# Post-norm residual in a hybrid decoder layer: weight product ahead of the root, update in one VectorE instruction, gate copies one tile ahead

## The diff under test

GpSimd no longer updates H; it keeps the roots, the masks and its DMA. VectorE's `wscale` becomes `gained`, which multiplies by the weight alone and waits for the sum of squares only where the sum reads the same banks, and a new `resid` on VectorE, which multiplies by the root and adds to H in one instruction. The two are placed at new points of VectorE's stream: one step apart in attention, the product ahead of the evacuation `mput` for output tiles 12 to 15, the update of a block's last feed-forward tile inside the next block's squares, and the update of a gate tile one tile later than its product. ScalarE's bf16 copy of H for the gate's transposes moves from ahead of the sigmoid of its own round to behind the sigmoid of the round before.

```diff
-                def resid(v, src):          # GpSimd
-                    kind, t = v
-                    pl.wait_ge(s_tm, HUN[v])
...
-                    pl.tensor_tensor(H[:, t, :], H[:, t, :], src, ALU.add).then_inc(s_hu, 1)
...
                     root()
-                    resid(("g", t), TG[t % 2])
...
-                        pe.wait_ge(s_tm, {0: 16, 1: 15}[t] if t < 2 else 16 + t - 1)
+                        v = ("w", 15 - t) if t < 2 else ("f", t - 2)
+                        pe.wait_ge(s_tm, HUN[v])
...
+                def bcopy(t):
+                    act.wait_ge(s_hu, HUN[("f", t)])
+                    act.wait_ge(s_gr, t - 1)
+                    act.copy(HB[t % 2], H[:, t, :]).then_inc(s_hb, 1)
+
+                bcopy(2)
                 for t in range(16):
-                    if t < 14:
-                        act.wait_ge(s_hu, HUN[("f", t + 2)])
-                        act.wait_ge(s_gr, t + 1)
-                        act.copy(HB[t % 2], H[:, t + 2, :]).then_inc(s_hb, 1)
                     act.wait_ge(s_g, t + 1)
...
                     act.activation(GT[t % 2]..., PS[:, b:b + 2, :], AF.Sigmoid).then_inc(s_sg, 1)
+                    if t < 13:
+                        bcopy(t + 3)
                     act.wait_ge(s_pr, t + 1)
                     sumsq(("g", t), EB[t % 2])
...
-                def wscale(v, b, dst, src=None):
-                    n, h = NIX[v], HUN[v]
-                    dve.wait_ge(s_rv, n + 1)
+                def gained(v, b, dst, src=None):
+                    h = HUN[v]
+                    if src is None:
+                        dve.wait_ge(s_va, NIX[v] + 1)
...
-                    dve.scalar_tensor_tensor(dst, PS[:, b:b + 2, :] if src is None else src,
-                                             RV[:, n:n + 1], GB, ALU.mult, ALU.mult).then_inc(s_tm, 1)
+                    dve.tensor_tensor(dst, PS[:, b:b + 2, :] if src is None else src,
+                                      GB, ALU.mult).then_inc(s_tm, 1)
+
+                def resid(v, src):
+                    n, (kind, t) = NIX[v], v
+                    dve.wait_ge(s_rv, n + 1)
+                    dve.wait_ge(s_tm, HUN[v])
+                    if kind == "w":
+                        dve.wait_ge(d_h[t // 4], 64)
+                    dve.scalar_tensor_tensor(H[:, t, :], src, RV[:, n:n + 1], H[:, t, :], ALU.mult, ALU.add).then_inc(s_hu, 1)
...
+                    if k - 2 in P.wo_at:
+                        resid(("w", P.jobs[P.wo_at[k - 2]][1]), TMP)
                     if k - 1 in P.wo_at:
-                        wscale(("w", P.jobs[P.wo_at[k - 1]][1]), 6, TMP)
+                        gained(("w", P.jobs[P.wo_at[k - 1]][1]), 6, TMP)
...
                 for t in range(4):
                     hnorm(t)
-                    if t in (1, 2):
-                        wscale(("w", 11 + t), WT_BANK[t - 1], TMP)
+                    if t in (1, 3):
+                        resid(("w", 12 + t // 2), TMP)
+                    if t != 2:
+                        tt = (12, 13, 0, 14)[t]
+                        gained(("w", tt), WT_BANK[tt - 12], TMP)
                     mput(t)
-                wscale(("w", 14), WT_BANK[2], TMP)
-                wscale(("w", 15), WT_BANK[3], TMP)
+                resid(("w", 14), TMP)
+                gained(("w", 15), WT_BANK[3], TMP)
                 for T in range(4):
                     for f in range(32):
+                        if f == 2:
+                            resid(("f", 4 * T - 1) if T else ("w", 15), TMP)
                         dve.wait_ge(s_rl, 32 * T + f + 1)
                         dve.tensor_tensor(U[:, f, :], U[:, f, :], U[:, f, :], ALU.mult).then_inc(s_u, 1)
-                        if f == 4 and T > 0:
-                            wscale(("f", 4 * T - 1), F2_BANK[(4 * T - 1) % 2], TMP)
                     for i in range(4):
                         t = 4 * T + i
                         if T < 3:
                             hnorm(t + 4)
                             mput(t + 4)
                         elif i >= 2:
                             hput(i - 2)
+                        gained(("f", t), F2_BANK[t % 2], TMP)
                         if i < 3 or T == 3:
-                            wscale(("f", t), F2_BANK[t % 2], TMP)
+                            resid(("f", t), TMP)
                 for t in range(16):
...
                     if t > 0:
-                        wscale(("g", t - 1), 0, TG[(t - 1) % 2], EB[(t - 1) % 2])
-                wscale(("g", 15), 0, TG[1], EB[1])
+                        resid(("g", t - 1), TG[(t - 1) % 2])
+                    dve.wait_ge(s_pr, t + 1)
+                    gained(("g", t), 0, TG[t % 2], EB[t % 2])
+                resid(("g", 15), TG[1])
```

More of the change, by code:

```diff
@@ L484, in root @@
                     nni += 1
-                def resid(v, src):
-                    kind, t = v
-                    pl.wait_ge(s_tm, HUN[v])
[L489 to L494, removed]
-                    pl.tensor_tensor(H[:, t, :], H[:, t, :], src, ALU.add).then_inc(s_hu, 1)
                 nwo = 0
@@ L519, in _ @@
                         root()
-                    if k - 1 in P.wo_at:
-                        resid(("w", P.jobs[P.wo_at[k - 1]][1]), TMP)
                 for i in range(4):
@@ L525, in _ @@
                     root()
-                    resid(("w", t), TMP)
                 for T in range(4):
@@ L531, in _ @@
                         root()
-                        resid(("f", 4 * T + i), TMP)
                     if T == 2:
@@ L1023, in wscale @@
                         dve.wait_ge(s_hu, h - lag)
[L1024 to L1027, removed]
+                    dve.tensor_tensor(dst.rearrange("p (b x) -> p b x", b=2),
+                                      PS[:, b:b + 2, :] if src is None else src.rearrange("p (b x) -> p b x", b=2),
+                                      GB.rearrange("p (b x) -> p b x", b=2), ALU.mult).then_inc(s_tm, 1)
+                def resid(v, src):
[5 more added lines that the diff above has]
+                    dve.scalar_tensor_tensor(H[:, t, :], src, RV[:, n:n + 1], H[:, t, :], ALU.mult, ALU.add).then_inc(s_hu, 1)
                 def hnorm(t):
@@ L1198, in _ @@
                         dve.wait_ge(s_tm, HUN[("g", t - 2)])
+                        dve.wait_ge(s_va, NIX[("g", t - 2)] + 1)
                     dve.tensor_tensor(EB[t % 2].rearrange("p (b x) -> p b x", b=2), PS[:, 4:6, :],
```

## What the kernel has to compute

```python
def rms_norm(x, g):
    y = x * lax.rsqrt(jnp.mean(x * x, axis=-1, keepdims=True) + 1e-6)
    return y * g

# x: (8, 2048, 1024) float32, one layer
a = rms_norm(h, g_attn_pre)
z = a @ w_in                      # 8 FoX heads, 8 sliding-window heads of 64
mix = concat(fox(z), swa(z)) @ w_out
h = h + rms_norm(mix, g_attn_post)
m = rms_norm(h, g_ff_pre)
y = jnp.square(jax.nn.relu(m @ w_ff1)) @ w_ff2       # width 4096
h = h + rms_norm(y, g_ff_post)
gate = jax.nn.sigmoid(h @ w_ple_gate)
e = (p @ w_ple) * gate                                # p: 256 wide
h = h + rms_norm(e, g_ple_post)
```

## Baseline

| what | value |
|---|---|
| time, median of 3 | 1097.97 us (1097.27 to 1101.08) |
| the profiled execution's own time | 1101.28 us |
| its span on the slowest core | 1099.8 us |
| TensorE busy | 904.5 us (82%) |
| VectorE, ScalarE, GpSimd busy | 374.9, 411.8, 202.5 us |
| L1024, product by root and weight, VectorE | 1283 ns each (32 of them, from PSUM) |
| L495, residual add, GpSimd | 2363 ns (32), 2350 ns (16) |
| 380 to 514 us, end of attention | TensorE busy 94.10 us, granted clock 0.86 |
| 514 to 537 us, output tiles 12 to 15 | TensorE busy 18.32 us, clock 0.90 |
| 537 to 1004 us, feed-forward | TensorE busy 451.23 us, clock 1.00 |
| 1004 to 1099 us, gate stage | TensorE busy 73.11 us, clock 0.95 |
| 380 to 540 us, transposes (L609) waiting for the product L1024 | 10.3 us, 3 times |
| gate stage, one tile, from one L1199 to the next (1038.43 to 1043.79 us) | 5.36 us, TensorE idle 0.43 to 0.44 of it before the transposes |

### Profiler output for the unedited kernel

How to read it: one execution, slowest core, us unless ns; L and a number is a source line. 1 busy time by engine, 2 the same in 40 slices (tenths; PEclk the granted TensorE clock), 3 DMA queues, 4 the chain that set the end, 5 groups by cost and what they waited for, 6 DMA issues and landing times.

```text
span 1099.8 us, 15915 instructions; the slowest of 8 cores (1085.4 to 1099.8 us)
## 1 busy us (share of the span) xinstructions
PE 904.5 (82%) x5498; PEld 436.7 (40%) x5596; DVE 374.9 (34%) x645; ACT 411.8 (37%) x657; POOL 202.5 (18%) x275
## 2 busy tenths in 40 slices
PE   1348886977888777676899899998999999999994
PEld 0124443533444333333344444444444444444441
DVE  0214454646535342334622213212222122112553
ACT  2003454574656665664232113310331123213553
POOL 1000011010000032324400211012101210123555
PEclk9969998999989888888999999999999999999997
DMA  9960579999900840105643004400341023501222
GB/s 174 145 185 11 142 105 129 153 136 133 138 21 21 206 178 3 57 1 181 260 154 115 1 1 153 153 1 1 115 153 39 0 77 115 108 8 39 96 105 107
DMA packets 17661, 107.76 MB, mean 98 GB/s; under 512 B 2448, under 2 KB 2576, under 8 KB 10160
## 3 DMA queue, kind: packets, MB, share of 16 engines
q1 hardware_dynamic: 14464, 79.45, 21.8%
q0 software_dynamic: 3120, 27.28, 18.4%
HBM read 125.55 MB, written 25.23 MB: 137 GB/s over the span
## 4 chain that ended last, share of the span: by engine, by line
PE 60%; DVE 11%; POOL 8%; issue 8%; DMA 7%; ACT 3%; another core or an unknown queue 2%; POOLq 0%; DVEq 0%; SPq 0%; ACTq 0%
PE ps L548 58%; POOL MH L495 5%; DMA MW<-rscr 4%; DMA MC<-gT 3%; POOL MC L483 2%; DVE MW L1064 2%; DVE MU L1024 2%; DVE MX L1024 2%; DVE MU L1157 2%; PE ps L609 1%; DVE MX L1035 1%; POOL MC L481 1%; PE ps L709 1%; ACT MU L850 1%
## 5 line engine op out<-in xcount | busy, mean ns | idle before, releaser
L548 PE MATMUL ps<-MW,MU 128*128 128x65 bf16 (+1 forms) x2337 | 299.2, 276 | 33.4 <-DVE MU L1109 13.4
L548 PE MATMUL ps<-MO 128*128 128x512 bf16 x1287 | 284.6, 379 | 1.3
L548 PEld LDWEIGHTS ps<-MW,MU 128*128 128x128 bf16 x2360 | 162.0, 100 | 191.0 <-issue 58.6
L548 PEld LDWEIGHTS ps<-MO 128*128 128x128 bf16 x1312 | 128.0, 98 | 153.0
L919 ACT ACTIVATE MU<-ps 128x512 bf16<-128x512 f32 x128 | 76.4, 597 | 183.1 <-PE ps L548 182.7
L1182 DVE TENSOR_TENSOR MU<-MU 128x512 bf16<-128x512 bf16 x128 | 58.7, 459 | 176.4 <-ACT MU L919 176.2
L548 PE MATMUL ps<-MU,MH 128*128 128x512 bf16 x395 | 102.1, 407 | 18.9 <-DVE MC L980 7.3
L1024 DVE SCALAR_TENSOR_TENSOR MX<-ps,MC,MX 128x1024 f32<-128x1024 f32 x32 | 41.1, 1283 | 193.5 <-POOL MC L483 193.5
L864 ACT ACTIVATE MX<-ps 128x1024 bf16<-128x1024 f32 x32 | 32.7, 1021 | 196.2 <-PE ps L548 196.2
L481 POOL TENSOR_TENSOR MC<-MC 128x1 f32<-128x1 f32 x64 | 13.2, 207 | 413.9 <-ACT MX L864 413.9
L505 POOL TENSOR_SCALAR_AFFINE_SELECT MW<-MW 128x256 f32<-128x256 f32 x64 | 26.7, 421 | 336.8 <-DVE MW L1064 336.7
(11 more groups left out here) (100 smaller groups left out, 617.1 us busy)
## 6 DMA issues: line engine op xcount, KB each, us to landing
MO<-w1scr SPq DMA_DIRECT2D x32, 1024.0 KB, 5.2
w1scr<-w_ff POOLq DMA_DIRECT2D x8, 1024.0 KB, 17.3
MW<-rscr SPq DMA_DIRECT2D x16, 512.0 KB, 9.9
w2scr<-w_ff POOLq DMA_DIRECT2D x8, 1024.0 KB, 37.4
MH<-xh SPq DMA_DIRECT2D x16, 512.0 KB, 18.5
MW<-w2scr SPq DMA_DIRECT2D x4, 2048.0 KB, 18.3
y<-MH SPq DMA_DIRECT2D x16, 512.0 KB, 2.6
MH<-xs SPq DMA_DIRECT2D x3, 2048.0 KB, 34.0
```

The source lines that it names most:

```text
L548: return pe.matmul(out, lhsT, rhs, start=start, stop=stop, skip_group_check=True)
```

## On the chip

Faster: a run takes 3.1% less time than it did.

The changed kernel took 1063.54 us (median; 1062.10 to 1067.04) beside 1097.62 us (1096.42 to 1101.08) for the kernel before: ratio 0.9688, 95% interval 0.9668 to 0.9708, 34.1 us less.

What follows compares the result with a forecast made beforehand. The prediction took TensorE to bound the kernel. Its terms summed as 1098 - 13.5 - 6 - 6 - 4 + 1, about 1069.5 us, with a range of 1063 to 1078.

Steps and rivals of the forecast that it cites:

- Feed-forward: Second feed-forward product: nine TensorE waits before a transpose, for roots behind GpSimd's residual add, would go; 13.5 us off.
- Gate stage, per tile: Gate stage: TensorE's 6.9 us wait for the bf16 copy would go with the copy one tile ahead; 6 us off.
- VectorE's load: Gate stage: VectorE would get 4.4 us of work per tile, below the 4.9 us that TensorE needs.
- The end: Last tile: only the root and one 1.3 us VectorE instruction would follow the sum; 6 us off.
- Woven output tiles: Last part of attention: shorter bank waits and masks not queuing behind adds, against twelve more VectorE instructions; 4 us off.
- Output tiles 12 to 15: Output tiles 12 to 15: the product now stands ahead of a transpose's evacuation; 1 us on.
- The way to a slower kernel: Feed-forward: busier TensorE loses clock, 1.00 to 0.93, giving up 35 us, for about 1104 us; slower given 0.03.

## Review

### Why the prediction was right, and where it was too small

The forecast was 1069.5 us with a range of 1063 to 1078; the kernel took 1063.54, inside it near its lower end. The gain was 34.1 us where 28.5 were added up. Part of this is luck. The changed stages together lost 37.2 us; had the medians moved by as much, the time would have been 1060.4 us, outside the range. Why the medians moved less is not shown; attention before the first output tile, which the change does not touch, differs by 11 to 14 us from core to core, and the slowest core sets the time.

**Main cause.** TensorE bounds the kernel, and three places where it stood still behind another engine's stream are gone or shorter. They carry the stages' 37 us: 14.9 in the feed-forward, 14.8 in the gate stage, 8.6 in the woven output tiles, less 1.1 in output tiles 12 to 15. In the feed-forward and the gate stage the awaited result stood in line behind work that TensorE did not wait for; in the woven tiles VectorE's whole stream stood still for a root that the product did not need (about 3 of the 8.6 us there are TensorE's clock, as told below). (The stages are means of eight cores in one execution of each kernel, whose own times differ by 38.6 us, 1101.28 to 1062.69; the medians differ by 34.1.)

**Feed-forward: forecast 13.5 us off, measured 14.9.** The step said that nine waits before a transpose come from roots that GpSimd takes only after its 2.35 us residual add. That is shown. With nothing changed in the kernel before but the order of root and add on GpSimd, in the feed-forward alone, the stage went from 466.1 to 451.2 us, the full change's value, with the add still there. With the product held behind the root again in the full change, the stage stayed at 451.2 us. So in this stage neither the fused update on VectorE nor the earlier product is needed; GpSimd's queue was the whole cause. The listed waits sum to 13.5 us; the stage lost 14.9, for TensorE's recorded busy time fell too, from 452.7 to 451.2 us. So each of the nine stops cost about 0.16 us beyond its listed wait; what makes up this part is not shown. The forecast that the tile would be ready about 2 us before TensorE reaches the transpose was a little high: it was 1.3.

**Gate stage, per tile: forecast 6 us off, measured 9.1.** The step said that TensorE waits for a bf16 copy behind the sum of squares on ScalarE. Moving the copies alone in the kernel before brought the tile from 5.36 to 4.76 us and the stage from 95.0 to 87.3 us; the full change without that move had a tile of 5.43 us and a stage of 89.9 us, and the 13 waits for the copy were back (7.5 us). The size was short because I took TensorE's own need as 5.36 less the 0.44 idle, 4.9 us; it is 4.76, at the same granted clock of 1.00. A stop costs more than its listed wait here too: 13 waits of 6.9 us in all and 9.1 us gained, and with the copies put back 7.5 us of waits and 9.7 us lost, 0.17 us beyond each wait both times, as in the feed-forward. VectorE's load was sized right, 4.40 us measured against 4.4. The 9.1 are the stage's 14.8 less the 5.7 of the end.

**The end: forecast 6 us off, measured 5.7.** The step said that the last root queues behind the add of the tile before, on GpSimd, and that only the root and one VectorE instruction would be left. From the start of the last gate product to the end of the span it took 14.85 us before and 9.15 after. With the copies alone moved in the kernel before it took 15.8 us, and with the copies alone put back in the changed kernel 9.1, so this part is owed to the adds leaving GpSimd.

**Woven output tiles: forecast 4 us off, measured 8.6. This is the term that was mis-sized most.** I counted 1.1 us at each of three waits for a bank, and a little for masks that no longer queue on GpSimd. The bank waits did fall from 10.3 to 7.0 us, 1.1 each. What I missed is that VectorE itself stood waiting for the root in the old order, so every attention instruction behind the product came later: the waits for the score additions fell from 4.7 to 2.9 us and that for the last normalisation from 4.2 to 2.8. With the product held behind the root in the full change, the woven part took 128.7 us and the waits were 10.1, 6.5 and 3.9 us. With these twelve tiles on the old path it took 127.8. So the earlier product gives 9.5 us and the extra update on VectorE takes 0.9 back; whatever the masks gave, which I had on the gain side, is inside this 0.9 and was not measured by itself.

Part of the 8.6 us is the clock. Stretches of the woven part, in the changed kernel on cores 3 and 6, then in the kernel before on core 3 (length, busy us of TensorE, weight loads, VectorE, ScalarE, GpSimd, with instructions; then granted clock, DMA share, GB/s):

```profile
381.70:497.80 116.10, 86.44 (x752) 43.15 (x748) 55.39 (x80) 78.16 (x131) 19.25 (x45) 0.90 0.21 71
380.30:503.30 123.00, 93.75 (x753) 45.33 (x748) 55.52 (x79) 77.89 (x131) 19.20 (x45) 0.85 0.18 63
383.90:511.90 128.00, 92.74 (x750) 45.47 (x748) 47.86 (x68) 78.46 (x132) 44.99 (x57) 0.85 0.19 67
```

The same work takes TensorE 86.4 us busy on core 3 and 93.8 on core 6, whose clock was lower. The two gains can be told apart by TensorE's idle time (length less busy) on the six cores of each kernel whose traces hold all of this part's matmuls. The idle time was 35.2 to 36.1 us before and is 29.3 to 30.4 after, whatever a core's clock: the shorter waits are worth about 6 us. The busy time was 91.3 to 92.8 us before, at a clock of 0.85 or 0.86, and is 86.4 to 93.8 after, at 0.85 to 0.90: about 3 us less on the mean, but not less on core 6. So even the waits alone gave more than the 4 us forecast. With the product held behind the root the idle time was 36.6 to 36.8 us, with the twelve tiles on the old path 35.2 to 36.1, on such cores.

In slices of this part the clock falls from 1.00 to 0.50, TensorE's two levels 2.4 and 1.2 GHz, often after TensorE has stood mostly idle: on core 3 it was busy 0.27 us of the 2.5 from 409.2 to 411.7 us, and the next slice has 0.63. The Trainium skill says in "TensorE: Matmul & The Clock Gate" (What's actually happening) that idleness gates TensorE to half its clock and activity releases it; these slices agree. They do not tell which core falls: with 1.51 and 1.52 us busy in the first 2.5 us of the part, core 3 kept 1.00 in the next two slices and core 6 fell to 0.78 and 0.54. Which core keeps the clock was not controlled. A second kernel with this part as changed, the one with the copies put back, took 120.2 us for it, and two more with the part as before took 127.6 and 127.8; by these the gain is 7.4 to 8.6 us.

**Output tiles 12 to 15: forecast 1 us on, measured 1.1, but not by the mechanism forecast.** The step said that the product now stands ahead of a transpose's evacuation on VectorE and delays it. TensorE's waits in this stage are the same before and after, 4.5 us for the normalised tiles and 0.7 us for a copy, and its idle time is 5.1 us before and 5.3 after (cores 3 and 0). What grew is its busy time: on most cores 20.4 us at a granted clock of 0.89 before and 21.0 at 0.86 after, and 22.4 at 0.82 on two cores after. So the number came out by luck, and why the clock is lower there stays open. With the product held behind the root the stage took 30.2 us, with waits of 6.0 us for the normalised tiles and 1.3 us more for an evacuation: the new order needs the early product.

**The way to a slower kernel did not come.** It was a lower clock in a busier feed-forward. That stage's granted clock is 1.00 before and after, with TensorE busy for all of its 451.2 us.

The Trainium skill ("GPSIMD Engine Reference", Engine selection) recommends VectorE for elementwise work and puts GpSimd at about half its speed for two inputs. This case's instructions agree on the speed, 2.36 us for the add against 1.28 for the fused update. But for the feed-forward, speed was not the point: the slow add did no harm once it stood behind the root. At the end of the kernel it was different: there the last add itself, 2.34 us, stood in the way.

### What to carry to other kernels

When an engine with a fixed stream does both a long job with slack and a short one that the critical engine waits for, look first at their order: taking the short one first gave here the same 14.9 us as moving the long one to another engine. A stop of TensorE costs somewhat more than the profile lists for it, here about 0.16 us each. When a wait stands at the head of a shared stream, count what stands behind it too, not only its own reader; here that was as much again as the wait itself. And when a post-norm's product by the weight can go ahead of its root, it frees the accumulator banks without waiting for the small engine.

### What was not expected of the hardware

GpSimd's power on 128x1 values took 0.55 us when alone or beside a VectorE product that reads one operand from PSUM, and 1.54 us when it started during the update that reads two operands from SBUF: 600.23 to 601.77 us, with the update on VectorE from 600.08 to 601.36. Over all 64 roots the mean is 835 ns, where the kernel before had a median of 550. The Trainium skill describes this in "SBUF — State Buffer" (SBUF: two separate sides): VectorE with two SBUF inputs and a GpSimd operation that reads SBUF take a port pair by exclusive lock, and the second one waits for the whole of the first. For this order the trace agrees, since the power ended 0.41 us after the update did. In the gate stage, where the product too reads two operands from SBUF, thirteen powers that started during it took 1.35 us. For the other order it shows no such wait: an update that started 0.14 us after a power kept its 1.28 us, and so did the power its 0.55.

```profile
712.52 0.55 POOL L483 TENSOR_TENSOR MC<-MC 128x1 f32<-128x1 f32 x1
712.66 1.28 DVE L1027 SCALAR_TENSOR_TENSOR MH<-MX,MC,MH 128x1024 f32<-128x1024 f32 x1
```

The longer power cost nothing in the feed-forward, where 1.3 us of slack were left before the transpose (602.7 to 603.99).

GpSimd's loop at 4.87 us a tile beside TensorE's 4.76 cost nothing during the gate stage either, when only the copies were moved; it showed in the end alone, 0.9 us later than in the kernel before (15.8 against 14.85).
